# LayerNorm sums of branch B: two chunks at once on four column strips of TensorE, then spread to all partitions

### What does this kernel compute?

```python
h = rmsnorm(x, norm_g)
proj = jnp.einsum("btd,de->bte", h, w_in)
glu = b_in[..., :W_B] * jax.nn.sigmoid(b_in[..., W_B:])
conv_b_out, new_b = causal_dwconv(prev_b, glu, conv_b_w)          # 31 taps
y_b = jax.nn.silu(layernorm(conv_b_out + conv_b_b, ln_b_g, ln_b_b)) * jax.nn.silu(b_z)

def layernorm(x, g, b):
    mu = jnp.mean(x, axis=-1, keepdims=True)
    xc = x - mu
    return xc * lax.rsqrt(jnp.mean(xc * xc, axis=-1, keepdims=True) + EPS) * g + b
```

### Which lines change?

`stats()` now takes two chunks together. Its four operands (chunk, square, chunk, square) go through four matmuls with 128x32 weights of ones, each on its own strip of 32 columns, into one held bank, so strips 0 and 2 hold sums and strips 1 and 3 sums of squares. A new `split()` copies that bank to a temporary as a bf16 part and a bf16 remainder. `finish()` begins with four matmuls with 128x128 weights, a selection matrix that holds 1/(32 x 1024) on the strips wanted, which add the strips and parts and put mean and mean square on all partitions. `stats()` runs right before the next two chunks of the convolution (one step later than before); `finish()` and the first `apply()` move, for the first tile from steps 1 and 4 to 3 and 5, for the second from units 2 and 5 of `stage_bz` to 4 and 6.

```diff
             def chunk(self, j):
-                    for _ in range(3 if len(self.grp) > 1 else 2):
+                    for _ in self.grp:
                         b = S.bank()
                         S.held.add(b)
...
             def stats(self):
-                for j, cs in self.pend:
...
-                                e.matmul(bank_ap(hb[0], NT), lhsT=ones[:, :], rhs=ca[:, 0:NT], start=(j == 0), stop=(j == 7))
-                                return e.matmul(bank_ap(hb[1], NT), lhsT=ones[:, :], rhs=ca[:, NT:2 * NT], start=(j == 0),
-                                                stop=(j == 7))
...
+                (j, c0), (_, c1) = self.pend
+                for k, seg in enumerate(self.grp):
+                    NT = seg.NT
+                    hb = self.held[k]
+                    rhs = [tb(seg, c)[:, o:o + NT] for c in (c0, c1) for o in (0, NT)]
+                    def f(e, hb=hb, NT=NT, rhs=rhs, j=j):
+                        for q in range(4):
+                            ins = e.matmul(ps[32 * q:32 * q + 32, hb * 512:hb * 512 + NT], lhsT=ones[:, 0:32], rhs=rhs[q],
+                                           start=(j == 0), stop=(j == 6))
+                        return ins
...
+            def split(self):
+                self.hl = tm.one()
...
+                    ACT(t[:, 0:NT], bank_ap(hb, NT), AF.Copy, PSR(hb), (rt,))
+                    TT(t[:, NT:2 * NT], bank_ap(hb, NT), t[:, 0:NT], ALU.subtract, PSR(hb) + (rt,), (rt,))
...
             def finish(self):
...
+                        for i, a in enumerate((a1, a2)):
+                            for p in range(2):
+                                ins = e.matmul(a, lhsT=selm[:, i, :], rhs=t[:, p * NT:(p + 1) * NT], start=(p == 0), stop=(p == 1))
...
-                    STT(tv(seg, t2), a2, 1.0 / D, tv(seg, t1), ALU.mult, ALU.subtract, rb + (TR(seg, t1),), (TR(seg, t2),))
+                    TT(tv(seg, t2), a2, tv(seg, t1), ALU.subtract, rb + (TR(seg, t1),), (TR(seg, t2),))
...
# stage_a, step()
-                    if h == 1 and d == 1:
-                        cv[0].stats()
+                    if h == 1 and d == 3:
                         cv[0].finish()
-                    if h == 1 and 4 <= d < 12:
-                        cv[0].apply(d - 4)
-                    if d >= 5 and d % 4 == 1:
-                        cv[h].stats()
+                    if h == 1 and 5 <= d < 13:
+                        cv[0].apply(d - 5)
                     if d % 4 == 2:
+                        if d > 2:
+                            cv[h].stats()
+                        elif h == 1:
+                            cv[0].stats()
+                            cv[0].split()
                         cv[h].chunk((d - 2) // 2)
                         cv[h].chunk((d - 2) // 2 + 1)
...
# stage_bz
                     if n == 2:
                         cv1.stats()
+                        cv1.split()
+                    elif n == 4:
                         cv1.finish()
-                    elif 5 <= n < 13:
-                        cv1.apply(n - 5)
+                    elif 6 <= n < 14:
+                        cv1.apply(n - 6)
```

More of the change, by code:

```diff
@@ L238, in build_program @@
         ones = sb("ones", (128, 128), BF16)
+        selm = sb("selm", (128, 2, 128), BF16)
         epsc = sb("epsc", (128, 1), F32)
@@ L770, in stats @@
-                self.pend = []
+                (j, c0), (_, c1) = self.pend
[4 more added lines that the diff above has]
+                    def f(e, hb=hb, NT=NT, rhs=rhs, j=j):
+                        ins = None
+                        for q in range(4):
+                            ins = e.matmul(ps[32 * q:32 * q + 32, hb * 512:hb * 512 + NT], lhsT=ones[:, 0:32], rhs=rhs[q],
+                                           start=(j == 0), stop=(j == 6))
+                        return ins
+                    PE(f, (TR(seg, c0), TR(seg, c1), "ones"), PSR(hb), multi=True)
@@ new lines, in stats @@
+                tm.give(c0, c1)
+                self.pend = []
+            def split(self):
+                self.hl = tm.one()
+                for k, seg in enumerate(self.grp):
+                    NT = seg.NT
+                    hb = self.held[k]
+                    t = tb(seg, self.hl)
+                    rt = TR(seg, self.hl)
+                    ACT(t[:, 0:NT], bank_ap(hb, NT), AF.Copy, PSR(hb), (rt,))
+                    TT(t[:, NT:2 * NT], bank_ap(hb, NT), t[:, 0:NT], ALU.subtract, PSR(hb) + (rt,), (rt,))
+                for b in self.held:
+                    S.held.discard(b)
@@ L772, in finish, with f @@
             def finish(self):
-                for seg in self.grp:
+                for k, seg in enumerate(self.grp):
                     NT = seg.NT
-                    hb = self.held
-                    if not seg.smp:
-                        a1, a2, rb = bank_ap(hb[0], NT), bank_ap(hb[1], NT), PSR(hb[0], hb[1])
-                    else:
-                        a1 = bank_ap(hb[2], NT)
-                        a2 = ps[:, hb[2] * 512 + NT:hb[2] * 512 + 2 * NT]
-                        rb = PSR(hb[2])
+                    t = tb(seg, self.hl)
+                    if seg.smp:
+                        b = S.bank()
+                        banks = (b, b)
+                        a1, a2 = bank_ap(b, NT), ps[:, b * 512 + NT:b * 512 + 2 * NT]
+                    else:
+                        banks = (S.bank(), S.bank())
+                        a1, a2 = bank_ap(banks[0], NT), bank_ap(banks[1], NT)
+                    def f(e, a1=a1, a2=a2, t=t, NT=NT):
+                        ins = None
+                        for i, a in enumerate((a1, a2)):
+                            for p in range(2):
+                                ins = e.matmul(a, lhsT=selm[:, i, :], rhs=t[:, p * NT:(p + 1) * NT], start=(p == 0), stop=(p == 1))
+                        return ins
+                    rb = PSR(*sorted(set(banks)))
+                    PE(f, (TR(seg, self.hl), "selm"), rb)
@@ L784, in finish @@
                     rm, rr = ("mean", seg.lnk), ("rstd", seg.lnk)
-                    ACT(seg.mean[:, 0:NT], a1, AF.Copy, rb, (rm,), scale=1.0 / D)
-                    ACT(tv(seg, t1), a1, AF.Square, rb, (TR(seg, t1),), scale=1.0 / D)
-                    STT(tv(seg, t2), a2, 1.0 / D, tv(seg, t1), ALU.mult, ALU.subtract, rb + (TR(seg, t1),), (TR(seg, t2),))
+                    ACT(seg.mean[:, 0:NT], a1, AF.Copy, rb, (rm,))
+                    ACT(tv(seg, t1), a1, AF.Square, rb, (TR(seg, t1),))
+                    TT(tv(seg, t2), a2, tv(seg, t1), ALU.subtract, rb + (TR(seg, t1),), (TR(seg, t2),))
                     ACT(tv(seg, t1), tv(seg, t2), AF.Sqrt, (TR(seg, t2), "epsc"), (TR(seg, t1),), bias=epsc[:, 0:1])
@@ L790, in finish @@
                     tm.give(t1, t2)
-                for b in self.held:
-                    S.held.discard(b)
+                tm.give(self.hl)
             def apply(self, j):
@@ L1158, in build_program @@
         MEMSET(epsc[:], EPS, ("epsc",))
+        for i in range(2):
+            for q in range(4):
+                S.op("dve", lambda e, i=i, q=q: e.memset(selm[32 * q:32 * q + 32, i, :], 1.0 / (32 * D) if q % 2 == i else 0.0),
+                     writes=("selm",))
         t_id = tm.one()
```

### What did one profiled run look like?

One profiled execution on the slowest core, in us unless ns is written; L12 is line 12 of the kernel. 1 busy time (PEld: TensorE's weight loads), 2 busy tenths in 40 slices (PEclk: granted clock), 3 DMA queues, 4 the chain that ended last, 5 costly groups with the idle time before them and its releaser, 6 DMA issues.

```text
span 4387.3 us, 72796 instructions; the slowest of 8 cores (4359.4 to 4387.3 us)
## 1 busy us (share of the span) xinstructions
PE 4230.1 (96%) x25332; PEld 1966.7 (45%) x25332; DVE 2064.5 (47%) x3247; ACT 1578.7 (36%) x2568; POOL 251.9 (6%) x633
## 2 busy tenths in 40 slices
PE   4988999999999999999999999999999999999997
PEld 2444444444444444444444444444444444444443
DVE  2464534554345543465444653446434554345533
ACT  3235223363332532336242352325333362223622
POOL 1100002000010000100001000000001000010000
PEclk8999999999999999999999999999999999999998
DMA  8785668886555412552245422453225521345212
GB/s 177 172 197 133 150 144 210 187 174 152 127 187 150 128 65 82 172 150 96 77 159 150 141 77 77 142 150 115 77 106 185 145 105 68 130 143 156 71 71 85
DMA packets 188003, 579.60 MB, mean 132 GB/s; under 512 B 32928, under 2 KB 99200, under 8 KB 144128
## 3 DMA queue, kind: packets, MB, share of 16 engines
q1 hardware_dynamic: 157872, 446.63, 33.2%
q0 software_dynamic: 28544, 123.87, 13.3%
q10 hardware_dynamic: 1232, 4.46, 0.3%
HBM read 518.37 MB, written 128.05 MB: 147 GB/s over the span
## 4 chain that ended last, share of the span: by engine, by line
PE 88%; DMA 4%; DVE 3%; issue 2%; ACT 2%; SPq 0%; DVEq 0%; POOL 0%; ACTq 0%; POOLq 0%
PE ps L593 58%; PE ps L566 15%; PE ps L930 5%; PE ps L743 5%; PE ps L1112 3%; DMA tmp_t<-xp 1%; DVE tmp_t L256 1%; DMA tmp_t<-x 1%; DMA gls<-tmp_t 1%; ACT tmp_t L250 1%; DVE tmp_t L253 1%; PE ps L998 1%; PE ps L763 1%; PE ps L764 1%; DMA wring<-wblk 1%
## 5 line engine op out<-in xcount | busy, mean ns | idle before, releaser
L593 PE MATMUL ps<-hT,wring 128*128 128x512 bf16 x9216 | 2092.9, 380 | 22.7 <-DVE co L260 6.0
L593 PEld LDWEIGHTS ps<-hT,wring 128*128 128x128 bf16 x9216 | 890.5, 98 | 1104.6 <-issue 74.8
L253 DVE TENSOR_TENSOR tmp_t<-ps,tmp_t 128x512 f32<-128x512 f32 (+1 forms) x720 | 456.8, 638 | 1309.6 <-PE ps L593 1180.8
L250 ACT ACTIVATE tmp_t<-ps 128x512 f32<-128x512 f32 (+2 forms) x948 | 542.0, 587 | 978.7 <-PE ps L593 655.4
L566 PE MATMUL ps<-hT,wring 128*128 128x512 bf16 x3072 | 699.4, 382 | 16.5 <-ACT tmp_t L250 13.6
L250 ACT ACTIVATE tmp_t<-ps,pc 128x512 f32<-128x512 f32 (+1 forms) x432 | 277.3, 646 | 972.1 <-PE ps L593 914.7
L566 PEld LDWEIGHTS ps<-hT,wring 128*128 128x128 bf16 x3072 | 294.4, 98 | 350.2 <-issue 34.6
L250 ACT ACTIVATE tmp_t<-co 128x512 bf16<-128x512 f32 x256 | 157.2, 627 | 441.3 <-DVE co L260 429.6
L253 DVE TENSOR_TENSOR tmp_t<-tmp_t 128x512 f32<-128x512 f32 (+2 forms) x292 | 188.3, 645 | 184.2 <-ACT tmp_t L250 168.0
L743 PE MATMUL ps<-wring 128*32 128x512 bf16 (+1 forms) x4608 | 241.2, 362 | 17.5 <-DVE tT L253 5.1
L250 ACT ACT_TABLE_LOAD x155 | 198.9, 1283 | 147.6 <-PE ps L593 32.4
(11 more groups left out here) (107 smaller groups left out, 2528.8 us busy)
## 6 DMA issues: line engine op xcount, KB each, us to landing
wring<-wbf SPq DMA_DIRECT2D x204, 1024.0 KB, 5.9
wring<-wblk POOLq DMA_DIRECT2D x68, 1024.0 KB, 13.9
wbf<-wring SPq DMA_DIRECT2D x68, 1024.0 KB, 14.3
wring<-glp SPq DMA_DIRECT2D x288, 135.0 KB, 4.0
wring<-cwd SPq DMA_DIRECT2D x128, 256.0 KB, 5.0
tmp_t<-xp SPq DMA_DIRECT2D x56, 512.0 KB, 6.0
glp<-tmp_t POOLq DMA_DIRECT2D x128, 128.0 KB, 2.9
x<-tmp_t POOLq DMA_DIRECT2D x32, 512.0 KB, 6.4
```

Of the source, the lines that this page charges most:

```text
L250: S.op("act", lambda e: e.activation(out=out, in_=in_, func=func, **kw), reads=reads, writes=writes)
L253: S.op(eng, lambda e: e.tensor_tensor(out=out, in0=in0, in1=in1, op=op), reads=reads, writes=writes)
L593: ins = e.matmul(outs[i], lhsT=wk(sl[i], kk, jj * 128), rhs=rr[i][:, kk, 0:NT], start=(kk == 0), stop=(kk == 7))
```

### How fast was the old version?

| | before |
|---|---|
| median of 3 runs | 4384.3 us (4381.9 to 4389.05) |
| profiled execution | 4388.95 us, span 4387.3 us (slowest core) |
| PE busy | 4230.1 us, 96% of the span |
| DVE busy | 2064.5 us, 47% |
| ACT busy | 1578.7 us, 36% |
| chain of work that ended last | PE 88%, DMA 4%, DVE 3%, ACT 2%, issue 2% |
| granted TensorE clock, slowest core | 0.986 |

### What did the forecast say?

TensorE was taken to bound the kernel: 16 tiles save 27.5 us, eight isolated calls take back under 1 us and first passes 4 us, giving 4361 us, range 4354 to 4376.

### Faster or slower?

Change in run time: -0.59%.

The changed kernel takes 4364.58 us (median of 8 runs; 4390.28 us for the kernel before, timed beside it). The ratio is 0.9941, with a 95% interval of 0.9928 to 0.9955: 26 us faster, 20 to 32. Runs in which one die was slowed down as a whole are left out of every ratio here.

A forecast was written before the change was run, and what follows sets the result against it.

The forecast's parts named there:

- the sum: TensorE's stats work per tile: 3.45 us before, 1.73 after for stats and spreading; two tiles a pass make 3.46 us saved.
- TensorE bounds the kernel, and its time comes back one for one: Around the first tile's finish: TensorE busy all 60.00 us, VectorE 43.85, so saved TensorE time returns nearly one for one.
- A stats call of two chunks falls from 0.86 to 0.22 us, and the switch to strips is mostly paid: Stats calls: one four-strip round replaces four wide matmuls; three or four of a tile's four calls stand before convolution rounds.
- 16 tiles save 27.5 us: TensorE over all tiles: each saves 1.7 us on stats and spreading, 27.5 us for 16.
- `split()` costs one ScalarE and one VectorE operation a tile, hidden by two units of projections: Off TensorE: split adds these two operations per tile, with two units of projection work to hide in.
- its sentence on the other side: Waits for split and banks, some 2 us in each of 16 tiles, turn the gain into 4390 us; slower 0.04.
- free banks, for the later finish of the second tile: End of the z stage: finish two units later pushes the second tile's normalising there; free banks absorb most of it.
- The first passes lose some of the gain, 4 us taken off: First passes: transfers and start-up also make TensorE wait, so some gain is lost; 4 us taken off.
- The delay between split and finish (one step in the first tile, two units in the second) is enough: Between split and finish: two units of projection work were expected to hide split's operations; no separate size given.

### Why was the prediction right, and where it was not?

The main cause of the outcome is TensorE time that went away. With 128 columns for each operand in place of strips, and all else left as in the changed kernel, the steady passes (3 to 8) took 4.3 us more each; with the changed kernel's one new wait removed, they took 3.3 to 3.6 us less than before, which is the 3.46 us that the sum forecast. Yet the kernel as changed keeps only 1.2 to 1.5 us of that in a steady pass: of the 26 us on the mean core (the average over the eight) 17 came in passes 1 and 2 and 7.5 in the five steady passes. That the time of 4361 us was met (4364.6) is in part luck: a loss that the sum left out and a gain that it did not foresee nearly cancelled.

- **TensorE bounds the kernel, and its time comes back one for one.** Right. With every stats round issued twice each steady pass grew by 1.52 us: eight rounds of 0.22 us, less 0.22 by which a wait shrank. The ratio to before went from 0.994 to 0.998.
- **A stats call of two chunks falls from 0.86 to 0.22 us, and the switch to strips is mostly paid.** Right: 0.22 us in front of the convolution, where seven of a pass's eight calls stand, and 0.33 us (1458.40 to 1458.73 in the trace of the changed kernel) for the eighth, between wide matmuls. The trace shows the four matmuls of a call side by side: from 1388.06 on they are shown as 0.40 us long together, where one wide matmul is shown as 0.38, and the next round starts 0.22 us after them.
- **16 tiles save 27.5 us.** Right as TensorE's share. Set against the old matmuls at the same places, with no bank wait in either kernel, the strips saved (2571.0 - 2553.3) / 5 = 3.5 us a pass, 28 us over eight.
- **`split()` costs one ScalarE and one VectorE operation a tile, hidden by two units of projections.** This step failed, in the first tile of a pass: the sum put its wait at nothing. The units do hide the selection matmuls' wait for split, but `split()` gives its PSUM bank back when it is issued, not when it is read, and the second convolution chunk drew that bank. VectorE reached split's subtraction only after branch A's queue, so TensorE stood 1.94 us, once in each of passes 3 to 8, 11.6 us in all. Keeping the bank until the two chunks are issued removed every one of these waits and about 15 us (ratio 0.991 in place of 0.994). The prediction named waits "for split and for banks" in its sentence on the other side, at 2 us in each of 16 tiles; they were of that size, at six. Where it did count on free banks, for the later finish of the second tile, it was right: apart from this wait TensorE stood 3.0 us between 1390 and 4290 us, against 3.2 before.
- **The first passes lose some of the gain, 4 us taken off.** Wrong in sign. Passes 1 and 2 became 17 us shorter on the mean core. The old matmuls put at the new places, with their banks kept long enough, showed 10 us of that without any saving of TensorE's work (by the ratio, 0.9985, it was 7 us, 1 to 11), so it belongs to the new places or to the new order in which temporaries are handed out. Which of the two, and by which wait, stays open. One candidate is a store of the sample's v rows, for which ScalarE stands 16 to 18 us in pass 1 before and 8 to 11 us in pass 2 after; with the old matmuls at the new places it had gone to pass 2 in the same way. Taking the store out of the way was worth 17 us in either kernel and left passes 1 and 2 further apart (21.5 us), so its wait alone does not make the difference; but it also shortened a pass of the changed kernel in which that wait never stood, by 6.7 us, so it does not settle the matter.
- **The delay between split and finish (one step in the first tile, two units in the second) is enough.** Right, and it is needed: with finish issued right behind split TensorE stood 54.7 us in 16 places and the kernel was 75 us slower than the change, 1.1% over before.

The account on the mean core, in which the run at the new places comes from another chip: places and order -8.7 us (4371.2 to 4362.5), strips without the bank wait -33.9 (to 4328.6), the bank wait with what hangs on it +16.3 (to 4344.9); together -26.3 us. The middle term is larger than 28: outside the five steady passes it is 16 us, where three passes at 3.5 would be 10.6; what the surplus consists of was not tried.

### What carries over to other kernels?

When a kernel's tiles rotate through a pool of banks or buffers, ask of each one not only how many are free, but who reads it last and how deep in that engine's queue the reader stands at the moment it is given back: a bank returned when its last read was issued, and not when it was done, cost this change more than half of its steady gain, and the same slip at two banks made a mere move of calls 61 us slower. Time a steady pass from a marker in the trace, apart from the first passes; the total alone would have shown a forecast met, and hidden both errors. A control that moves calls without changing them must keep the buffers' lives as well as the places, or it measures the buffers.

### What did the runs show of the hardware?

Some waits of TensorE cost more than their length. Of those read here (core 7 with finish right behind split, core 3 with the old matmuls moved) all 22 of 3.53 us and longer did. Behind the 1.94 us stand in the changed kernel the granted clock stayed at 1.00; in stretches around it:

```profile
1390.20:1392.10 1.90, 0.00 (x0) 0.01 (x1) 1.80 (x4) 0.00 (x0) 0.00 (x0) 1.00 0.42 100
1392.10:1394.00 1.90, 1.88 (x33) 0.90 (x34) 0.53 (x1) 1.19 (x2) 0.00 (x0) 1.00 1.10 240
```

With finish right behind split, four of eight stands of 2.7 to 2.9 us were followed by selection matmuls at half speed (1.86 us in place of 1.02) and four were not. Behind a stand of 3.77 us the clock read 0.60 in the mean of 1.80 us and then 0.50 for 2.00 us, which cost 1.6 us more; the work was slower behind all eight stands of that length or longer. Behind a stand of 4.10 us, in the kernel with the old matmuls moved, eight matmuls took 3.57 us, where eight take 1.89 at full clock (timeline of TensorE on core 3, at 315.25), and the stretches after it, to 1942, were granted 0.50:

```profile
1936.86 3.57 PE L593 MATMUL ps<-hT,wring 128*128 128x512 bf16 x8 [4.10 <-DVE tmp_t L256]
```
```profile
1938.00:1940.00 2.00, 2.00 (x6) 0.73 (x5) 1.15 (x1) 0.74 (x2) 0.00 (x0) 0.50 0.00 0
1940.00:1942.00 2.00, 2.00 (x6) 0.66 (x5) 2.00 (x1) 0.60 (x1) 0.00 (x0) 0.50 0.00 0
```
